# One-hots of four tokens by one equality on VectorE, the gate multiplied in on ScalarE

**Trace summary.** One profiled execution on the slowest core, in us unless ns is written; L12 is line 12 of the kernel. 1 busy time (PEld: TensorE's weight loads), 2 busy tenths in 40 slices (PEclk: granted clock), 3 DMA queues, 4 the chain that ended last, 5 costly groups with the idle time before them and its releaser, 6 DMA issues. The chain is left out here.

```text
span 3762.6 us, 49492 instructions
## 1 busy us (share of the span) xinstructions
PE 3357.6 (89%) x17238; PEld 2900.1 (77%) x17238; DVE 2630.6 (70%) x5218; ACT 1224.2 (33%) x1704; POOL 859.5 (23%) x616
## 2 busy tenths in 40 slices
PE   0889979878889999999969988898888999999996
PEld 0775558878889999988847655788888899999885
DVE  0245549989968876768843454699897878766786
ACT  0224433223333333333322344322333333333332
POOL 0021000001125544433311110000111444444332
PEclk9999989989999999999989999999999999999998
DMA  4730012446689988879945100234567989888895
GB/s 67 209 105 1 1 47 78 139 142 234 251 319 344 358 313 277 275 242 352 352 136 130 57 1 1 83 112 140 196 232 274 353 327 355 304 276 263 294 353 193
DMA packets 325330, 769.65 MB, mean 205 GB/s; under 512 B 48662, under 2 KB 203798, under 8 KB 290870
## 3 DMA queue, kind: packets, MB, share of 16 engines
q1 hardware_dynamic: 251446, 499.26, 39.5%
q0 software_dynamic: 73728, 268.47, 19.9%
HBM read 689.02 MB, written 86.51 MB: 206 GB/s over the span
## 5 line engine op out<-in xcount | busy, mean ns | idle before, releaser
L155 POOL DMA_INDIRECT g_ring<-in_peer_u,g_idx x256 | 329.9, 1289 | 1302.6 <-DVE g_ring L165 688.9
L218 PE MATMUL o_bank<-v_hi,w_hi 128*128 128x512 f32 x1536 | 599.3, 390 | 11.9 <-DVE w_lo L1395 11.9
L220 PE MATMUL o_bank<-v_hi,w_lo 128*128 128x512 f32 x1536 | 600.1, 391 | 0.0
L219 PE MATMUL o_bank<-v_lo,w_hi 128*128 128x512 f32 x1536 | 600.0, 391 | 0.0
L155 POOL DMA_INDIRECT g_ring<-in_peer_v,g_idx x256 | 400.6, 1565 | 650.6 <-DVE x_sb L173 600.7
L1380 DVE TENSOR_TENSOR v_lo<-v_raw,v_hi 128x2048 fp32r<-128x2048 f32 x128 | 293.1, 2290 | 211.0 <-ACT v_hi L1321 210.9
L218 PE MATMUL h_bank<-x_hi,ws_hi 128*128 128x384 f32 x1152 | 386.9, 336 | 4.5 <-PEq L1062 4.5
L220 PE MATMUL h_bank<-x_hi,ws_lo 128*128 128x384 f32 x1152 | 387.2, 336 | 0.0
L219 PE MATMUL h_bank<-x_lo,ws_hi 128*128 128x384 f32 x1152 | 386.6, 336 | 0.0
L165 DVE SCALAR_TENSOR_TENSOR g_ring<-g_ring,x_sb 128x1024 f32<-128x1024 f32 x256 | 307.9, 1221 | 91.7 <-DMA g_ring<-in_peer_u,g_idx 90.9
L1321 ACT CAST v_hi<-v_raw 128x2048 fp32r<-128x2048 f32 x128 | 244.8, 1912 | 346.2 <-PE o_bank L220 331.5
(11 more groups left out here) (179 smaller groups left out, 6192.3 us busy)
## 6 DMA issues: line engine op xcount, KB each, us to landing
ws_raw<-in_uT SPq DMA_DIRECT2D x128, 1024.0 KB, 7.0
v_raw<-in_peer_v SPq DMA_DIRECT2D x128, 1024.0 KB, 7.2
gates_T<-gate_stage SPq DMA_DIRECT2D x12, 4096.0 KB, 15.0
g_raw<-gates_T SPq DMA_DIRECT2D x128, 384.0 KB, 8.9
w_raw<-in_w_in SPq DMA_DIRECT2D x24, 1024.0 KB, 6.0
ws_raw<-hidden_T SPq DMA_DIRECT2D x56, 384.0 KB, 5.0
ws_raw<-in_peer_wq SPq DMA_DIRECT2D x16, 1024.0 KB, 5.5
hidden_T<-r_hid SPq DMA_DIRECT2D x32, 384.0 KB, 5.8
```

Source lines behind the costliest of these rows:

```text
L155: nc.gpsimd.indirect_dma_start(out=tail.ring[n % RING][:, :], out_offset=None, in_=table.rearrange("l e d -> (l e) d"), in_offset=bass.Ind ...
L218: nc.tensor.matmul(out, lh, rh, start=start, stop=False)
L219: nc.tensor.matmul(out, lh, rl, start=False, stop=False)
L220: return nc.tensor.matmul(out, ll, rh, start=False, stop=stop)
```

**Timings so far.**

| what | value |
|---|---|
| median of 3 runs | 3771.78 us (3770.36 to 3776.98) |
| profiled execution, its span | 3764.4 us, 3762.6 us |
| whole span, busy: PE, DVE, ACT | 89%, 70%, 33% |
| 920 to 980 us (in the gates stage of layer 1), busy: PE, DVE, ACT | 51.80, 56.22, 21.84 us of 60, granted clock 0.93 |
| the weight splits of DVE (L1115), 12 in each layer | starts from 840.1 to 1053.8 us and from 2672.9 to 2884.4 us |
| one first one-hot L1123 (mean), one second L1126 (median) | 356 ns x768, 680 ns x192 |
| ACT's PSUM copy L1201 | 587 ns x192 |

**Computes.**

```python
def peer_ffn(x, wq, keys, u_tab, v_tab):
    ...
    e1 = jnp.take_along_axis(i1, ci // PEER_TOPK, axis=-1)
    e2 = jnp.take_along_axis(i2, ci % PEER_TOPK, axis=-1)
    idx = e1 * PEER_N_KEYS + e2
    g = jax.nn.softmax(sc, axis=-1)
    ...
    def chunk(args):
        xc, ic, gc = args
        u = u_tab[ic]
        h = jax.nn.gelu(jnp.einsum('chkd,cd->chk', u, xc).astype(jnp.float32), approximate=False)
        w = (gc * h).astype(x.dtype)
        return jnp.einsum('chk,chkd->cd', w, v_tab[ic])
```

**Patch.** DVE writes the plain one-hot A of four tokens in one equality, as it already does for B. ACT then multiplies each token's 128x128 block of A in place by its gate, one value per partition, four instructions a unit, and TensorE waits for ACT instead of DVE. ACT does this one unit ahead of its PSUM copy. At the head of each loop turn it does it for the turn's first unit, since the last unit of a turn does not work ahead.

```diff
-        ab_done, g_done, g_moved = sem("g_ab"), sem("g_prod"), sem("g_moved")
+        ab_done, gated, g_done, g_moved = sem("g_ab"), sem("g_gated"), sem("g_prod"), sem("g_moved")
...
             def onehots(i, k, u, free):
                 if free:
                     dve.wait_ge(g_done, i * (TPI * GU) + (k * GU + u - 1))
-                for t in range(GT):
-                    col = i * (TPI * GU * GT) + ((k * GU + u) * GT + t)
-                    nc.vector.tensor_scalar(A[u % 2][:, t, :], iota[:, :], key1[:, bass.ds(col, 1)],
-                                            gate[:, bass.ds(col, 1)], ALU.is_equal, ALU.mult)
                 col = i * (TPI * GU * GT) + (k * GU + u) * GT
+                nc.vector.tensor_tensor(A[u % 2][:, :, :], iota[:, None, :].to_broadcast([P, GT, NK]),
+                                        key1[:, bass.ds(col, GT)][:, :, None].to_broadcast([P, GT, NK]),
+                                        ALU.is_equal)
...
-                        pe.wait_ge(ab_done, i * (TPI * GU) + (k * GU + u + 1))
+                        pe.wait_ge(gated, i * (TPI * GU) + (k * GU + u + 1))
...
+            def weigh(i, n):
+
+                act.wait_ge(ab_done, i * (TPI * GU) + (n + 1))
+                for t in range(GT):
+                    col = i * (TPI * GU * GT) + (n * GT + t)
+                    ins = nc.scalar.activation(A[n % 2][:, t, :], A[n % 2][:, t, :], ACT.Copy,
+                                               scale=gate[:, bass.ds(col, 1)])
+                ins.then_inc(gated, 1)
+
             def body(i, first):
+                weigh(i, 0)
                 for k in range(TPI):
                     split_u(i, k + 1, not first or k >= 1)
                     if not first and k % TPS == 0:
                         act.wait_ge(stored[k // TPS], i * 16)
                     for u in range(GU):
+                        if k * GU + u + 1 < TPI * GU:
+                            weigh(i, k * GU + u + 1)
                         act.wait_ge(g_done, i * (TPI * GU) + (k * GU + u + 1))
```

**Forecast.** The prediction took the tensor engine as nearly the limit in the gates stage. Growth of 8 x 0.9 + 4 x 1.6 + about 3 = 16.6 us a layer, twice 33 us, gave 3805 us, taken as 3810 us, range 3786 to 3855.

**After the run.** New time over old: 1.0057, so slower.

The changed kernel takes 3793.72 us (median of 4 runs, 3792.16 to 3798.27) against 3772.33 us (4 runs, 3770.36 to 3776.98): slower by 0.57%, ratio 1.0057, 95% interval 1.0039 to 1.0074.

What follows compares the result with a forecast made beforehand.

Steps and rivals of the forecast that it cites:

- VectorE gains some 0.43 us a unit, and that alone does not decide: Gates stage: VectorE's first one-hots fall from 1.10 to about 0.68 us; where VectorE is late, ScalarE's 0.9 us nearly cancels it.
- Weighing takes about 0.9 us a unit: Gates stage: four added ScalarE multiplications, from a 0.28 us 128x128 copy with overlap, in series between VectorE and TensorE.
- Undisturbed units stay at 1.94 us: Gates stage: an undisturbed unit, products then six hidden matmuls, takes about 1.94 us, 15.5 us for a group's eight.
- The wait after the split stays at about 2.3 us: At unit 5, after VectorE's 2.28 us split and a dot: TensorE's 2.48 us idle time stays at about 2.3 us.
- Some 0.8 us of small VectorE waits vanish in a group with three dots: Gates stage: about 0.8 us a group saved in groups with three dots, almost nothing in a layer's first four.
- That wait keeps bringing the lower clock, and new waits may bring more of it: After unit 5's wait two units run at the lower clock, some 1.7 us more; new stalls might lower it now and then.
- the term of 0.9 us for each of the eight groups with three dots: Gates stage, later groups: 1.7 us later products at the start against some 0.8 us of vanished waits; 8 x 0.9 a layer.
- A new wait of 1.7 us opens at each group's start, behind the weight cast: Group start: ScalarE does GELU and a 1.91 us cast before weighing unit 1, whose products begin 1.7 us later.
- The loop's turns cost 3 us a layer: At the turns of the gates-stage loop, where nothing is weighed ahead: about 3 us more a layer.
- The sum of 16.6 us a layer: Gates stage: growth of 8 x 0.9 + 4 x 1.6 + about 3 us a layer, 33 us for two.
- The allowance of 5 us for more of the lower clock: Added in case new stalls lower the clock now and then: forecast taken as 3810 us instead of 3805 us.
- The strongest way to the other side: ScalarE's queue absorbs weighing and cast, shorter VectorE work saves 0.8 us a group and part of the split stall: about 3745 us; faster 0.1.

**Why the prediction was right, and where its steps were off.**

The forecast was slower, 3810 us with a range of 3786 to 3855; the measured 3793.7 us lies in it. The direction and the kind of cost were right, the places of it only in part. (Here a unit is four tokens and a group eight units; "dots" are VectorE's dot products in a group, two in the first four groups of a layer and three in the other eight.) **The kernel became slower because the gate's multiplication now stands on ScalarE in series between VectorE and TensorE, with two one-hot buffers to cover both.** With VectorE's part of the change alone (the gate left out, TensorE waiting for VectorE) the kernel took 3701.1 us, 69.9 us less than the unchanged one. With ScalarE's part alone, on top of the old VectorE work, it took 3841.1 us, 70.1 us more. Both together took 3793.7 us. So the weighing costs 92.6 us on the fast VectorE version, more than the 69.9 us that the equality brings. With four one-hot buffers instead of two, the same work took 3751.6 us, 42 us less and faster than the unchanged kernel. Of the 21 us that the two-buffer version loses, 13.4 us go when ScalarE's loop is written out and also works ahead over its turns.

Step by step:

- *VectorE gains some 0.43 us a unit, and that alone does not decide.* The size was right. The first one-hots take 0.69 us in one instruction where four took 1.10 us, and the second ones start 0.61 us after them instead of 1.03 us. The prediction did not say how much that was worth without ScalarE, which is 70 us: the wait after VectorE's weight split falls from 2.5 to 1.1 us, and behind it the granted clock was 1.00 in all 16 groups with three dots.
- *Weighing takes about 0.9 us a unit.* This term was too small. In the changed kernel one 128x128 multiplication in SBUF takes 0.39 us and four take 1.28 us, so they follow each other by (1.28 - 0.39) / 3 = 0.30 us. The 0.28 us of the copy that it was taken from was a copy from PSUM; the overlap assumed, some 0.07 us an instruction, was near the measured 0.09 us. The Trainium skill, VectorE: DVE Perf Modes, section on the TRN2 errata, puts a ScalarE operation from SBUF to SBUF at 224 cycles plus one for each element at 1.2 GHz, and explains it by latency that each instruction pays anew. By that figure 128 elements take an estimated 293 ns; the measured distance of 0.30 us from one to the next agrees, while the profile shows 0.39 us for a single one.
- *Undisturbed units stay at 1.94 us.* This was implied, and missed slightly. From products to freed buffer 1.27 us, VectorE 1.29, hand-over 0.14, ScalarE 1.28 and hand-over 0.06 make 4.04 us for two units, 2.02 us each, and the trace has 2.00 to 2.06 us for many of them.
- *The wait after the split stays at about 2.3 us.* Right: TensorE idled 2.24 us there, 2.48 us before. With VectorE's part alone it was 1.1 us, so the weighing adds 1.1 to 1.2 us to it.
- *Some 0.8 us of small VectorE waits vanish in a group with three dots.* Too much: units 1 to 4 took 6.4 us before and 6.1 us in the changed kernel, since they now run at the slower pace of about 2.02 us. The groups with two dots had been read at 16.7 us each; the trace has 17.57 us.
- *That wait keeps bringing the lower clock, and new waits may bring more of it.* This is the step that failed, and with it the term of 0.9 us for each of the eight groups with three dots, 7.2 of the 16.6 us a layer. Before, the two units after the wait took 2.86 and 2.70 us, at a granted clock of 0.69 or 0.70 in 15 of 16 groups; in the changed kernel they took 2.07 and 2.00 us in 12 of 16, at 1.00. That gave back 1.5 us, so away from the turns such a group stayed at 20.5 us (20.4 before) where 21.3 us had been forecast. Between the loop's turns only the groups with two dots became longer, by 1.4 us (1.6 forecast).
- *A new wait of 1.7 us opens at each group's start, behind the weight cast.* Right: 1.59 us of idle time, products 1.9 us later than before. Cutting the cast to 0.29 us removed 1.47 us of it, yet the whole went down only 5.6 us, to 3788.1 us, because the lower clock came back after the split in all 16 groups with three dots and took 1.46 us in the one that was compared. Moving the cast behind unit 1's weighing moved the wait to unit 2 (3.45 us between units) and left 3797.7 us. ScalarE has no room: eight times 1.19 us of weighing and 0.56 us of copy are 14 us, and with the cast and two GELUs it was busy 16.4 us in a group that TensorE could do in 15.5 us. A cast cut into pieces, placed between the units, was not tried.
- *The loop's turns cost 3 us a layer.* Too little. With ScalarE's loop written out and the next turn's first unit weighed ahead the kernel took 3780.3 us, 13.4 us less, 6.7 us a layer. At the first turn the lost head start alone put 1.9 us between two units. At the second turn ScalarE idled 2.51 us (2.17 us in layer 2) for nothing that the profile shows. The Trainium skill, Runtime: NRT & Kernel Launch, section Instruction fetch mechanics, says that a taken branch whose target is not in the instruction memory's two pages must wait for a fetch. The trace agrees in that ScalarE, with 128 more multiplications in the loop, idles at the jump back, and with the loop written out it does not; what it waits for was not measured by itself, and the two instruction queues have the same 78 packets each in the unchanged and the changed kernel.

The sum of 16.6 us a layer thus agrees with the 16.2 and 15.9 us of the two profiled executions partly by luck: the groups with three dots away from the turns gave almost nothing where 0.9 us each had been forecast, and the turns much more: the four groups beside them grew by 13.1 and 10.6 us in the two layers. The allowance of 5 us for more of the lower clock was on the wrong side. The medians, 21 us apart, show less than the profiled pair, since that execution of the kernel before was about 8 us under its median and that of the changed kernel 4.5 us above its own. Against the medians, the forecast growth of 38 us (33 us by its sum) was well over the measured 21 us.

The strongest way to the other side had been that ScalarE's queue absorbs weighing and cast and TensorE does not wait at a group's start. The 1.59 us wait there, and the wait that only moved when the cast moved, show that it does not.

Left open is why equal waits lower the clock in one kernel and not in the other. With the cast cut, 2.22 us of idle time were followed by a granted clock of 0.70; in the changed kernel 2.24 us were followed by 1.00. The latter has one more wait, of 1.6 us, some 10 us earlier. That this is the reason was not shown. With the cast moved behind unit 1's weighing, where a wait of 1.2 us came earlier, the clock fell in 4 of 16 groups, as in the changed kernel; but with ScalarE's part alone it fell in 12 of 16, although the earlier wait of 1.6 us was there as well (its waits after the split were 2.5 to 2.8 us).

**What to carry to other kernels.**

Work moved to an idle engine is free only if it is also off the chain: with two buffers, a third engine between producer and consumer adds its time to the delays of the producer (here 1.1 us of wait after VectorE's split without the weighing, 2.2 to 2.3 us with it), so count the buffers before the busy shares (ScalarE went from 33% to 38% busy and became the thing TensorE waits for). When a stage has to be handed through, give it buffers first: two more of each one-hot turned a loss of 21 us into a gain of 20 us. Look for the longest instruction that shares the in-order queue with the new work, and for what happens at the loop's turns, where nothing is done ahead.

**What the runs showed of the hardware that was not expected.**

- Time saved at one wait can be lost again to TensorE's clock at another. Three kernels with different waits (unchanged, changed, cast cut) had groups of 20.43, 20.48 and 20.46 us, since the lower clock, worth 1.5 to 1.7 us, took what a shorter wait had given, or gave back what a longer one had cost. With both waits made shorter, by VectorE's part alone, the group fell to 16.88 us.
- A wait of 2.44 to 2.48 us that came back in every group was followed by a granted clock of 0.69 or 0.70 over the next 5.5 us in 15 of 16 groups of the unchanged kernel. Waits of 1.1 to 1.9 us at the same place, by VectorE's part alone, were followed by 1.00 in all 16.
- Four ScalarE multiplications of 128x128 in SBUF take 1.28 us, while one copy of 128x512 from PSUM takes 0.57 us.
- ScalarE idles 2.2 to 2.5 us at the jump back of a loop that holds 128 more instructions than before, where the smaller loop showed no gap. In every variant that kept the weighing in the loop, TensorE's units there were 6.2 to 6.6 us apart (2.0 us with the loop written out).
- The kernels with the shortest stage have the longest waits of ScalarE's cast for its load: up to 1.3 us in the changed kernel, up to 3.1 us with four buffers (a stage of 231 us a layer) and up to 4.4 us with VectorE's part alone (206 us). In the last it lengthened TensorE's wait by no more than 0.7 us, in the one with four buffers by up to 3.2 us, as there the weighing stands behind the cast.
